# mLSTM values never formed: decayed weights times rows of x, then the value weights

**Trace summary.** The page is one execution under the profiler, slowest core; times in us unless marked ns, Lnnn a source line. Parts: engine busy times, 40 slices in busy tenths (PEclk is TensorE's granted clock), DMA queues, the critical chain, the costliest instruction groups (busy, mean ns, idle before and its releaser), DMA issues.

```text
span 358.7 us, 3501 instructions; the slowest of 8 cores (354.5 to 358.7 us)
## 1 busy us (share of the span) xinstructions
PE 295.7 (82%) x1179; PEld 176.0 (49%) x1179; DVE 231.8 (65%) x569; ACT 105.3 (29%) x213; POOL 72.0 (20%) x73
## 2 busy tenths in 40 slices
PE   8999999999997999769778969689859487656662
PEld 6887998888885859722225522155212122111110
DVE  2758798283579263969969569743686835555365
ACT  4657784343692102233002210013100021000001
POOL 1000000000000000713432423425343145333000
PEclk9999999999999899968989998999987699999998
DMA  7994875904992999999999999999999999999961
GB/s 193 333 298 129 240 214 164 304 2 114 279 306 51 306 298 318 262 327 333 330 344 332 344 340 338 342 333 325 341 333 339 333 331 332 344 336 336 326 224 30
DMA packets 15122, 99.58 MB, mean 278 GB/s; under 512 B 1852, under 2 KB 2108, under 8 KB 4736
## 3 DMA queue, kind: packets, MB, share of 16 engines
q0 software_dynamic: 9360, 67.11, 55.5%
q1 hardware_dynamic: 5744, 32.24, 30.3%
HBM read 99.09 MB, written 0.26 MB: 277 GB/s over the span
## 4 chain that ended last, share of the span: by engine, by line
issue 39%; DMA 37%; PE 13%; DVE 6%; POOL 2%; SPq 1%; ACT 1%; DVEq 0%; POOLq 0%
DMA tile<-in_experts,eidx 34%; PE small L661 10%; DMA raw<-in_w_xm 3%; POOL tile L1239 2%; PE proj L607 2%; DVE xd L1188 1%; DVE adiag L1196 1%; SPq L305 1%; PE small L607 1%; SPq L307 1%; DVE xd L1085 0%; DVE xd L1079 0%; PE small L619 0%; ACT hi L691 0%; ACT gel L862 0%
## 5 line engine op out<-in xcount | busy, mean ns | idle before, releaser
L661 PE MATMUL small<-tile,adiag 128*64 128x512 f32 x256 | 126.9, 640 | 46.0 <-DVE adiag L1196 46.0
L1239 POOL DMA_INDIRECT tile<-in_experts,eidx x63 | 68.2, 1082 | 237.6 <-DVE eidx L1121 124.0
L1188 DVE CUSTOM_DVE_ANT_0 xd<-tile,h 128x1024 f32<-128x1024 f32 x64 | 78.4, 1224 | 41.6 <-DMA tile<-in_experts,eidx 38.7
L661 PEld LDWEIGHTS small<-tile,adiag 128*64 128x64 f32 x256 | 33.9, 146 | 137.0 <-DVE adiag L1196 81.7
L862 ACT ACTIVATE gel<-dots 128x1 f32<-128x1 f32 x64 | 12.6, 202 | 128.7 <-DVE dots L1188 128.6
L1196 DVE TENSOR_SCALAR adiag<-cst,gel,gate 128x64 f32<-128x64 f32 x64 | 22.6, 355 | 24.9 <-ACT gel L862 24.6
L907 DVE TENSOR_TENSOR lo<-raw,hi 128x1024 fp32r<-128x1024 f32 x20 | 23.4, 1219 | 11.0 <-ACT hi L700 11.0
L700 ACT ACTIVATE hi<-raw 128x1024 fp32r<-128x1024 f32 x20 | 19.9, 1048 | 14.9 <-DMA raw<-in_w_in 14.9
L375 PE MATMUL proj<-x_hi,hi 128*128 128x512 f32 (+1 forms) x64 | 23.4, 366 | 0.0
L375 PE MATMUL proj<-x_hi,lo 128*128 128x512 f32 (+1 forms) x64 | 23.2, 362 | 0.0
L375 PE MATMUL proj<-x_lo,hi 128*128 128x512 f32 (+1 forms) x64 | 23.1, 362 | 0.0
(11 more groups left out here) (231 smaller groups left out, 398.6 us busy)
## 6 DMA issues: line engine op xcount, KB each, us to landing
raw<-in_w_in SPq DMA_DIRECT2D x10, 1024.0 KB, 9.4
wo_m<-in_w_out SPq DMA_DIRECT2D x1, 2048.0 KB, 15.7
wo_a<-in_w_out SPq DMA_DIRECT2D x1, 2048.0 KB, 14.4
wq_first<-in_w_query SPq DMA_DIRECT2D x2, 1024.0 KB, 8.2
wq_b<-in_w_query SPq DMA_DIRECT2D x1, 2048.0 KB, 17.3
wq_c<-in_w_query SPq DMA_DIRECT2D x1, 2048.0 KB, 23.3
wq_d<-in_w_query SPq DMA_DIRECT2D x1, 2048.0 KB
x_raw<-in_xT SPq DMA_DIRECT2D x3, 512.0 KB, 9.0
```

Of the source, the lines that this page charges most:

```text
L661: ins = mm(acc_banks[i][0:T, :], adiag[n % DIAGS][:], tile[n % SLOTS][:, 1, i * 512:(i + 1) * 512], start=False, stop=n == TILES - 1)
L1188: v.tensor_tensor_reduce(out=xd[:], in0=tile[n % SLOTS][:, 0, :], in1=h1[:], scale=1.0, scalar=0.0, op0=ALU.mult, op1=ALU.add, accum_out=d ...
L1239: nc.gpsimd.indirect_dma_start(tile[n % SLOTS][:].rearrange("p a d -> p (a d)"), None, experts, bass.IndirectOffsetOnAxis(eidx[:, n // TOP ...
```

**Timings so far.**

| what | value |
|---|---|
| time, median of 3 runs | 356.96 us |
| profiled execution, span of the slowest core | 358.7 us |
| spans of the 8 cores | 354.5 to 358.7 us |
| TensorE busy, share of the span | 295.7 us, 82% |
| VectorE busy | 231.8 us, 65% |
| ScalarE busy | 105.3 us, 29% |
| DMA, moved and mean rate | 99.58 MB, 278 GB/s |
| first gather issued | 143.4 us |

**Computes.**

```python
proj = h @ w_in
q_a, k_a, v_a, x_m, v_m, o_m, gates = jnp.split(proj, SPLIT_POINTS, axis=-1)
...
# mLSTM, 4 heads of 128; v is v_m; P: decayed weights of one chunk
dlog = jnp.where(tril, bc[..., :, None] - bc[..., None, :] + ic[..., None, :], -jnp.inf)
P = jnp.exp(dlog - m_t[..., None]) * jnp.einsum('bhte,bhse->bhts', qc, kc)
num = w_inter[..., None] * jnp.einsum('bhvk,bhtk->bhtv', C, qc) + jnp.einsum('bhts,bhsv->bhtv', P, vc)
den = w_inter * jnp.einsum('bhtk,bhk->bht', qc, n) + jnp.sum(P, axis=-1)
h = num / jnp.maximum(jnp.abs(den), jnp.exp(-m_t))[..., None]
...
hn = ((ht - mu) * lax.rsqrt(var + LN_EPS)).reshape(B, S, MLSTM_WIDTH) * mh_norm_g
out = jax.nn.sigmoid(o_m) * hn
...
return jnp.concatenate([attn, mlstm], axis=-1) @ w_out
```

**Patch.**

`v_m` is not formed. The decayed weights `P` are split into high and low parts and multiplied with rows of x (which come as a new input, split like the weights): `zT = x^T P`, 1024 x 64 for each head. `zT` is then multiplied with the value weights `w_vm`, native and unsplit. Denominators come from a product with ones. The output gates OM and the attention values VA are computed ahead of it, the attention part of the output projection ahead of the mLSTM part, the loads are asked for in another order, and buffers are laid out anew; a wait of the gathers for `qry_done` goes with its buffer.

```diff
-XM, QA, KA, VM, OM, VA = range(6)
-SEGMENT_COLUMNS = (3, 0, 1, 4, 5, 2)
+XM, QA, KA, OM, VA, XT = range(6)
+SEGMENT_COLUMNS = (3, 0, 1, 5, 2, 4)
+VM_COLUMNS = 5
...
             sp.wait_ge(q_done, 1)
-            load_piece(VM, 0)
-            load_piece(VM, 1)
-            sp.dma_start(mask_sb[:], masks).then_inc(mask_in, 16)
-            sp.dma_start(mhg[:], mh_g.to_broadcast([T, W])).then_inc(mhg_in, 16)
-            sp.dma_start(xd[:], x_own).then_inc(xd_in, 16)
-            sp.wait_ge(k_done, PAIRS)
             load_piece(OM, 0)
             load_piece(OM, 1)
+            sp.dma_start(mask_sb[:], masks).then_inc(mask_in, 16)
+            sp.wait_ge(ka_half, 1)
+            load_piece(VA, 0)
+            for i in range(2):
+                sp.dma_start(mhg[i * T:(i + 1) * T].rearrange("p j e -> p (j e)"),
+                             mh_g[:, i * 2 * ME:(i + 1) * 2 * ME].to_broadcast([T, 2 * ME])).then_inc(mhg_in, 16)
+            sp.dma_start(xd[:], x_own).then_inc(xd_in, 16)
+            sp.dma_start(keys[:], sub_keys).then_inc(keys_in, 16)
+            sp.wait_ge(k_done, PAIRS)
+            load_piece(VA, 1)
+            sp.wait_ge(o_done, 1)
+            load_piece(XT, 0)
+            load_piece(XT, 1)
             sp.wait_ge(xc_ready, MH)
-            sp.dma_start(wo_m[:], w_out[:, HALF_K:KD, :]).then_inc(wo_m_in, 16)
-            sp.wait_ge(vm_done, NC_)
-            load_piece(VA, 0)
-            load_piece(VA, 1)
-            sp.wait_ge(st_done, 1)
-            sp.wait_ge(s_done, PAIRS)
             sp.dma_start(wo_a[:], w_out[:, 0:HALF_K, :]).then_inc(wo_a_in, 16)
             sp.wait_ge(p_ready, PAIRS)
             for i in range(2):
                 sp.dma_start(ln1_sb[:, i, :], ln1[i:i + 1, :].to_broadcast([P, D])).then_inc(ln1_in, 16)
-            sp.wait_ge(num_done, 1)
-            sp.dma_start(keys[:], sub_keys).then_inc(keys_in, 16)
             sp.wait_ge(va_done, KC)
+            sp.dma_start(w_vm[:], w_in[VM_COLUMNS]).then_inc(w_vm_in, 16)
+            sp.dma_start(wo_m[:], w_out[:, HALF_K:KD, :]).then_inc(wo_m_in, 16)
+            sp.wait_ge(z_done, len(z_banks))
             for i, arrived in enumerate((wq_first_in, wq_in[0])):
                 k = slice(i * HALF_K, (i + 1) * HALF_K)
                 sp.dma_start(wq_first[:, k, :], w_query[0, :, k, :]).then_inc(arrived, 16)
             sp.dma_start(wq_b[:], w_query[1]).then_inc(wq_in[1], 16)
+            sp.wait_ge(num_done, 1)
             sp.dma_start(wq_c[:], w_query[2]).then_inc(wq_in[2], 16)
-            sp.wait_ge(outm_done, 1)
             sp.dma_start(wq_d[:], w_query[3]).then_inc(wq_in[3], 16)
-            sp.wait_ge(out_done, 2)
+            sp.wait_ge(catm_done, 1)
...
+            pe.wait_ge(tap_done, MH)
+            for k in range(KD):
+                if k == HALF_K:
+                    turn_queries()
+                need_weights(KA, k)
+                for j in range(PAIRS):
+                    ins = three(pb[j][:, 0:KEYS], weights(KA, k, slice(j * P, (j + 1) * P)),
+                                (x_hi[:, k, SEEN], x_lo[:, k, SEEN]), False, k == 0, k == KD - 1)
+                    if k == KD - 1:
+                        ins.then_inc(k_done, 1)
+                if k == HALF_K - 1:
+                    ins.then_inc(ka_half, 1)
+            pe.wait_ge(gates_copied, 4)
+            stacked(qb[0][:], xo_hl, segment_parts(OM), o_done)
...
-            def mlstm_values(c):
-                if c < 2:
-                    pe.wait_ge(k_copied, c + 1)
-                else:
-                    pe.wait_ge(vm_copied, c - 1)
-                tall(pb[c % 2][:], VM, slice(c * P, (c + 1) * P), vm_done)
...
+            scores(0)
             scores(1)
-            mlstm_values(1)
+            values(0)
+            turn_weights(0)
+            turn_weights(1)
+            scores(2)
+            scores(3)
             pe.wait_ge(mq_copied, 1)
             for h in range(MH):
                 ins = mm(qb[3][:, (MH + h) * T:(MH + h + 1) * T], wmkT[:, h, :], mqT[:, h, :], start=True, stop=True)
             ins.then_inc(mk_done, 1)
-            turn_weights(0)
-            scores(2)
+            pe.wait_ge(o_ready, 1)
             pe.wait_ge(rows_ready, 1)
             for c in range(NC_):
                 nc.tensor.transpose(qb[0][:, c * MH:(c + 1) * MH], mn[:, c * P:(c + 1) * P], ident[0:MH, 0:MH])
...
                 ins = mm(qb[0][:, 2 * P + h * T:2 * P + (h + 1) * T], select[:, h * P:(h + 1) * P], neg_m[:],
                          start=True, stop=True)
             ins.then_inc(turned_rows, 1)
-            mlstm_values(2)
-            turn_weights(1)
-            scores(3)
-            mlstm_values(3)
-            turn_weights(2)
+            values(1)
+            pe.wait_ge(mk_copied, 1)
             pe.wait_ge(s_read, PAIRS)
             for c in range(NC_):
                 for h in range(MH):
                     ins = mm(qb[1 + c // 2][:, (c % 2 * MH + h) * T:(c % 2 * MH + h + 1) * T],
                              xc[:, h, c * P:(c + 1) * P], mkT[:, h, :], start=True, stop=True)
             ins.then_inc(st_done, 1)
-            pe.wait_ge(vm_copied, NC_ - 1)
-            stacked(pb[0][:], xo_hl, segment_parts(OM), o_done)
+            values(2)
+            turn_weights(2)
             turn_weights(3)
-            pe.wait_ge(ptm_ready, 2)
-            pe.wait_ge(vm_copied, NC_)
-            pe.wait_ge(pT_copied, 3)
-            for h in range(MH):
-                o = (qb[0], pb[3])[h // 2][0:T, h % 2 * (ME + 1):(h % 2 + 1) * (ME + 1)]
-                for c in range(NC_):
-                    ins = mm(o, decay[:, c, h, :], vm[:, c, h, :], start=c == 0, stop=c == NC_ - 1)
+            pe.wait_ge(p_lo_ready, 2)
+            for c in range(NC_):
+                for part in (p_hi, p_lo):
+                    ins = mm(qb[1][:, 0:MH * T], ones[:], part[:, c, :], start=c == 0 and part is p_hi,
+                             stop=c == NC_ - 1 and part is p_lo)
+            ins.then_inc(den_done, 1)
+            pe.wait_ge(w_lo_ready, (XT - QA + 1) * SUBS)
+            z_bank_free = [(va_copied, 2), (va_copied, KC), (pT_copied, 3), (pT_copied, PAIRS)]
+            for n, bank in enumerate(z_banks):
+                pe.wait_ge(*z_bank_free[n])
+                for k in range(2 * n, 2 * n + 2):
+                    ks = slice(k * P, (k + 1) * P)
+                    for c in range(NC_):
+                        ins = three(bank[:, k % 2 * MH * T:(k % 2 + 1) * MH * T], (xt_hi[:, c, ks], xt_lo[:, c, ks]),
+                                    (p_hi[:, c, :], p_lo[:, c, :]), False, c == 0, c == NC_ - 1)
+                ins.then_inc(z_done, 1)
+            pe.wait_ge(w_vm_in, 16)
+            pe.wait_ge(decay_args, 1)
+            for j in range(2):
+                for k in range(KD):
+                    pe.wait_ge(z_copied, k // 2 + 1)
+                    for half in range(2):
+                        h = 2 * half + j
+                        ins = mm(qb[0][half * T:(half + 1) * T, j * ME:(j + 1) * ME], zT[:, k, h * T:(h + 1) * T],
+                                 w_vm[:, k, h * ME:(h + 1) * ME], start=k == 0, stop=k == KD - 1)
             ins.then_inc(num_done, 1)
...
+            for k in range(HALF_K):
+                if k == 2:
+                    turn_outputs()
+                pe.wait_ge(cata_lo_ready, k + 1)
+                pe.wait_ge(wo_a_lo_ready, k + 1)
+                for part in (wo_a_hi, wo_a_lo):
+                    for i in range(2):
+                        mm(out_banks[i][:], cat_hl[:, k, :], part[:, k, i * 512:(i + 1) * 512],
+                           start=k == 0 and part is wo_a_hi, stop=False)
+            pe.wait_ge(catm_lo_ready, 1)
             for i in range(2):
                 for k in range(HALF_K):
-                    pe.wait_ge(cata_lo_ready, k + 1)
-                    pe.wait_ge(wo_a_lo_ready, k + 1)
-                    for part in (wo_a_hi, wo_a_lo):
-                        ins = mm(out_banks[i][:], cat_hl[:, k, :], part[:, k, i * 512:(i + 1) * 512],
-                                 start=False, stop=k == HALF_K - 1 and part is wo_a_lo)
+                    pe.wait_ge(wo_m_lo_ready, k + 1)
+                    for part in (wo_m_hi, wo_m_lo):
+                        ins = mm(out_banks[i][:], cat_hl[:, HALF_K + k, :], part[:, k, i * 512:(i + 1) * 512],
+                                 start=False, stop=k == HALF_K - 1 and part is wo_m_lo)
                 ins.then_inc(out_done, 1)
...
+            def copy_mixed(n):
+                act.wait_ge(z_done, n + 1)
+                run(zT[:, 2 * n:2 * n + 2, :].rearrange("p k s -> p (k s)"), z_banks[n][:],
+                    ACT.Copy).then_inc(z_copied, 1)
+            def high_weights(i):
+                act.wait_ge(ptm_ready, i + 1)
+                run(p_hi[:, 2 * i:2 * i + 2, :], decay[:, 2 * i:2 * i + 2].rearrange("p c h t -> p c (h t)"),
+                    ACT.Copy).then_inc(p_hi_ready, 1)
...
+            low_part(VA, 2)
```

(182 more changed lines are left out.)

187 lines of the change are left out of this document (72 added, 115 removed).

**Outcome.** The kernel needs nearly the same time, 0.46% less.

The changed kernel takes 356.12 us (median of 19 runs) against 357.67 us for the kernel before, a ratio of 0.9954 with a 95% interval of 0.9938 to 0.9971: 1.6 us faster, where 7 us were forecast. The comparison leaves disturbed runs out.

What follows compares the result with a forecast made beforehand. TensorE was taken to bound the stretch ahead of the gathers. Saving 5.7 us of work plus the old wait and slow clock gave 9.4 us; less 2 to 3 us of new gaps, about 7 us: 350 us, range 345 to 356.

Steps and rivals of the forecast that it cites:

- 5.7 us less work on TensorE: Ahead of the gathers: products removed, 25.6 us, less products added, 19.9 us.
- an old wait and its slow clock: TensorE's 1.96 us wait for the mLSTM outputs should go, with about 1.7 us of lowered clock around it.
- new gaps in the softmax stage: TensorE waits there, as scores, rows and decay have 16 us less of value products to hide behind: 2 to 3 us.
- the late load of the value weights: Danger: 2 MB asked for after the last attention values holds TensorE 8 us, clock falls, 360 us; no separate chance given.
- VectorE and its splitting: Alternative danger: same splitting in less time holds TensorE 8 us, clock falls, 360 us; no separate chance given.
- The pace of 0.12 us for a product of 256 columns: TensorE's new products with rows of x: estimated from 512 and 384 columns; 96 products take 11.5 us.
- The products with the value weights: TensorE, 32 native products of 128 columns: 7.4 us, at the old 3.7 us for 16.
- The stretch after the first gather "as before": From the first gather (143.4 us) on, DMA engines are 0.94 busy and the stretch is unchanged.

**Why the prediction was wrong.**

The forecast was 350 us (345 to 356), from 5.7 us less work on TensorE, 3.7 us of an old wait and its slow clock that should go, and 2 to 3 us of new gaps in the softmax stage. The kernel took 356.12 us, 1.6 us less than before instead of 7.

**Main cause.** The change moved the load of the mLSTM half of the output weights (`wo_m`, 2 MB) from 57 us to the moment of the last attention values (88 to 91.5 us), right behind 2 MB of value weights. It lands 13.4 to 17.1 us after it is asked for, and both ScalarE and VectorE have its splitting into high and low parts in their queues ahead of the mLSTM norm and of the attention parts, which don't need it. TensorE waits for those: 1.1 to 4.7 us by core, and on the core with 4.7 us it then ran 4.5 us at a granted clock of 0.50 (1.2 GHz). With nothing changed but the order of these instructions, that gap of 3.4 us on average was gone (0.3 or 0.4 us and 0.4 us are left at the later products with `wo_m`), and the kernel took 0.9834 (0.9809 to 0.9858) of the time before instead of 0.9933 (0.9909 to 0.9957) on the same chip, 3.6 us less. With the order kept and half of the weights loaded earlier, the gap was 0.8 us and the ratio 0.9811 (0.9746 to 0.9876), on another chip. The reordered kernel's gain, 6.0 us of 360.5, is close to the 7 us forecast, but partly by luck: the work saved was 3.7 us more than forecast (below), and on the core with its latest first gather 1.6 us of slow clock in the softmax stage and 0.8 us of gaps at the products with `wo_m`, which the forecast didn't have, went the other way.

**The step that failed** is that TensorE's wait of 1.96 us for the mLSTM outputs "should go, and with it the clock's fall around it" (3.7 us together). It went by where the mLSTM outputs are used, and didn't follow what else stands in the two queues in front of them. The old wait was itself one of queue order: in the kernel before, the high part of the mLSTM outputs was there at 109.5 us, and VectorE made the low part only at 114.8 us, behind seven subtractions of output weights (on the slowest core; the others lost 0 to 1.5 us). The old gap went; a longer one of the same kind came ahead of the attention part of the projection. Of the dangers that the forecast did name, the late load of the value weights did no harm: on the slowest core they landed 10.9 us after being asked for at 90.7 us, 2 us ahead of their use. The load queued behind them did. VectorE and its splitting, the other, did hold TensorE, but not for want of speed: it had been idle for 9.0 us when the first part of `wo_m` reached it.

**Removed and added products.** The pace of 0.12 us for a product of 256 columns, read off a line through 512 and 384, was right: 0.119 us. The products with the value weights were put at 7.4 us, from 3.7 us for half as many, and took 3.7 us. So the work saved was 25.6 - 16.2 = 9.4 us, not 5.7 us. That term was mis-sized because alternating products write the lower and the upper half of the output partitions: with all of one half first, the same 64 records took 6.06 us (why not the 7.4 us of the old pace is open). The Trainium skill has the rule in its page TensorE: Matmul & The Clock Gate, section "Part 3: Packing small matmuls — row/col tiling": products placed in different columns of the array run at the same time. The traces agree, 3.71 against 6.06 us. In the changed kernel itself the end of these products mostly moved the start of the wait behind them: with the slower order that wait was 0 to 2.2 us by core instead of 1.1 to 4.7.

**New gaps in the softmax stage.** Put at 2 to 3 us; the slowest core shows 2.3 us (0.9 for a split of the attention value weights, 1.2 in front of two softmax transposes, 0.2 for the gate rows). The cost after them was not counted: there the granted clock fell to 0.57 over 4 us, which made 24 value products take 7.2 us instead of 5.6.

**The stretch after the first gather "as before".** It was shorter, 212.8 instead of 216.1 us on average (214.2 instead of 215.9 us on the second chip). On the core with the latest first gather of the kernel before, DMA was 0.98 busy from 128 us to that gather; in the changed kernel on core 3 it was 0.15 busy from 134 to 142 us. In the reordered kernel, whose gathers start earlier still, the stretch was 215.6 us: the last query weights landed at 131.1 to 136.2 us in it (on the seven cores that show it), about when its gathers start, and at 132.0 to 136.5 us in the changed kernel on the same chip, 0.7 to 5.1 us ahead of them. With the last query weights (6 MB) asked for later the stretch was 216.5 us, but that compares two chips, so this part is likely and not shown.

**The slowest core.** The forecast had one sum for all cores. The first gathers, 4.5 us apart before, were 8.2 us apart after the change: a core that asked for `wo_m` at 88.7 us had it after 13.4 us and lost 1.1 us, one that asked at 91.1 us had it after 17.1 us and lost 4.7 us and the clock. The metric takes the worst. The wait of 1.96 us that was to go also came from the slowest core; three cores of that execution had none.

**What to carry to other kernels.**

When a load moves later, find every instruction that touches it in each engine's queue, and what stands behind those instructions: the price is paid by work that doesn't need the load. Do the same for an old wait before counting on it to go. Where a 17 us load and a queue order meet, mending either took away most of the wait here, and moving a few instructions costs no memory. On several cores, forecast the core on which the load lands last, not the mean.

**What the runs showed of the hardware.**

- Native float32 products with 64 stationary columns took 3.71 us for 64 records when they alternated between partitions 0 to 63 and 64 to 127 of the output, and 6.06 us one half after the other, a factor of 1.6.
- With 4 MB asked for by each of the 8 cores at 88 to 92 us, the second half landed after 13.4 to 17.1 us; with 3 MB the last part landed after 10.5 to 13.3 us. In both traces of the changed kernel the three cores that asked first waited least (13.4 to 14.3 us).
- After gaps of 0.9, 0.6, 0.6 and 0.2 us in the softmax stage the granted clock was 0.57 over 4 us on core 3 of the changed kernel, while it stayed at 1.00 on the same core on the second chip, after gaps of 1.1, 0.6 and 0.6 us: such small gaps cost a core 1.6 us or nothing (8 products at 0.43 instead of 0.23 us).
